# Two projection units run on scaled inputs before the shift arrives: a two-layer transformer stack on one Trainium2 core

**Profile.** How to read it: one execution, slowest core, us unless ns; L and a number is a source line. 1 busy time by engine, 2 the same in 40 slices (tenths; PEclk the granted TensorE clock), 3 DMA queues, 4 the chain that set the end, 5 groups by cost and what they waited for, 6 DMA issues and landing times.

```text
span 1620.0 us, 25097 instructions
## 1 busy us (share of the span) xinstructions
PE 1593.2 (98%) x9191; PEld 1323.2 (82%) x9191; DVE 1097.9 (68%) x1347; ACT 849.0 (52%) x1168; POOL 558.2 (34%) x886
## 2 busy tenths in 40 slices
PE   7999999999999999999999989999999999999999
PEld 4897788879877888788888978888888889888887
DVE  3888988889758765765657876555655556765554
ACT  2565533436655434576766665444544445664443
POOL 1102011000002564278964201555244643105553
PEclk9999999999999999999999999999999999999999
DMA  9976889874745765475654436656465655355652
GB/s 342 361 241 215 311 301 314 272 267 137 253 157 191 235 197 185 153 217 186 195 179 145 132 106 190 206 181 205 158 208 182 205 183 179 116 174 189 200 184 101
DMA packets 225918, 330.17 MB, mean 204 GB/s; under 512 B 10583, under 2 KB 187320, under 8 KB 225838
## 3 DMA queue, kind: packets, MB, share of 16 engines
q1 hardware_dynamic: 210480, 276.93, 52.4%
q0 software_dynamic: 14960, 52.06, 9.5%
q10 hardware_dynamic: 398, 0.11, 0.0%
HBM read 327.97 MB, written 1.09 MB: 203 GB/s over the span
## 4 chain that ended last, share of the span: by engine, by line
PE 90%; DVE 5%; ACT 2%; issue 1%; DMA 1%; SPq 0%; DVEq 0%; ACTq 0%
PE bank L2995 44%; PE bank L2719 26%; PE bank L2707 9%; PE bank L2677 3%; PE bank L2689 1%; DVE s_wL L2017 1%; PE bank L2829 1%; DMA s_late<-in_w_ada 1%; PE bank L2774 1%; PE bank L3007 1%; PE bank L2862 0%; ACT s_wH L1526 0%; PE bank L2845 0%; DVE s_x L2375 0%; DVE s_t L2360 0%
## 5 line engine op out<-in xcount | busy, mean ns | idle before, releaser
L2017 DVE TENSOR_TENSOR s_wL<-s_raw,s_wH 128x2048 fp32r<-128x2048 f32 x251 | 581.8, 2319 | 273.0 <-ACT s_wH L1526 272.3
L1526 ACT ACTIVATE s_wH<-s_raw 128x2048 fp32r<-128x2048 f32 x254 | 485.1, 1910 | 178.1 <-PE bank L2719 121.8
L237 POOL COPY s_mix<-s_mix 32x128 f32<-32x128 f32 x576 | 320.5, 556 | 378.5 <-DVE s_mix L2273 356.0
L2995 PE MATMUL bank<-s_wH,s_hH 128*128 128x512 f32 x1056 | 416.0, 394 | 3.4 <-DVE s_hL L2427 2.9
L2995 PE MATMUL bank<-s_wH,s_hL 128*128 128x512 f32 x1056 | 411.4, 390 | 0.0
L2995 PE MATMUL bank<-s_wL,s_hH 128*128 128x512 f32 x1056 | 411.2, 389 | 0.0
L2995 PEld LDWEIGHTS bank<-s_wH,s_hH 128*128 128x128 f32 x1056 | 198.2, 188 | 49.0 <-issue 5.8
L2995 PEld LDWEIGHTS bank<-s_wH,s_hL 128*128 128x128 f32 x1056 | 198.2, 188 | 41.8
L2995 PEld LDWEIGHTS bank<-s_wL,s_hH 128*128 128x128 f32 x1056 | 198.4, 188 | 40.4 <-issue 0.5
L2719 PE MATMUL bank<-s_wH,s_aH 128*128 128x512 f32 x496 | 194.3, 392 | 1.2 <-ACT s_gate L1534 1.0
L2719 PE MATMUL bank<-s_wH,s_aL 128*128 128x512 f32 x496 | 193.2, 389 | 0.0
(11 more groups left out here) (480 smaller groups left out, 2334.4 us busy)
## 6 DMA issues: line engine op xcount, KB each, us to landing
s_raw<-in_w_ffn_in SPq DMA_DIRECT2D x88, 512.0 KB, 5.0
s_raw<-in_ffn_w_gate SPq DMA_DIRECT2D x88, 512.0 KB, 3.9
s_raw<-in_ffn_w_up SPq DMA_DIRECT2D x88, 512.0 KB, 4.9
s_raw<-in_ffn_w_down SPq DMA_DIRECT2D x88, 512.0 KB, 4.2
s_late<-in_w_ada POOLq DMA_DIRECT2D x11, 2048.0 KB, 10.7
s_raw<-in_w_ffn_out SPq DMA_DIRECT2D x44, 512.0 KB, 4.4
s_late<-in_w_ada POOLq DMA_DIRECT2D x18, 1024.0 KB, 5.8
s_raw<-in_w_in_ab SPq DMA_DIRECT2D x24, 512.0 KB, 9.2
```

The costliest lines, as they stand in the source:

```text
L237: return eng_copy(dst[32 * j:32 * j + 32, :, g, :], src[32 * g:32 * g + 32, :, j, :])
L1526: A(wH[:, slot, :], raw[:, slot, :], ACT.Copy).then_inc(hi_ready, 1)
L2017: TTn(wL[:, slot, :], raw[:, slot, :], wH[:, slot, :].bitcast(F32), ALU.subtract).then_inc(lo_ready, 1)
L2995: last = mm(bank[gu_bank(name, i, tt)][:], h, w[:, k, :], start=(half == 0 and k == 0 and j == 0), stop=(half == 1 and k == 3 and j == 2), ...
```

**Old kernel.**

| | us |
|---|---|
| three runs | 1618.28, 1620.87, 1620.77; median 1620.77 |
| the profiled execution | 1621.67 |
| its span in the trace | 1620.0 |
| TensorE busy in it | 1593.2 (98%) |
| VectorE, ScalarE, GpSimd busy | 1097.9, 849.0, 558.2 |

**Task.**

```python
ada = jax.nn.silu(c) @ w_ada[l] + b_ada[l]          # 1024 -> 6 * 1024
sh1, sc1, g1, sh2, sc2, g2 = [a[:, None, :] for a in jnp.split(ada, 6, axis=-1)]
h = x * (1.0 + sc1) + sh1                            # (1, 256, 1024)
qa, ka, va, qb, kb, vb = jnp.split(h @ w_in_ab, ...) # 1024 -> 3072
```

**Patch.** The two scale pieces are now the first two (`FIRST` = (2, 3, 0, 1)). Units 0 and 1 are multiplied with x that is only scaled (`scaled`), from banks 4 and 5. Their raw weights are loaded to other places (`kept`), where they stay. When the shift pieces are in, `shifted` adds the shift to `t32` and splits it anew for unit 2 and later, and `shift_sums` and `shift_columns` multiply the shift by the kept weights. The result (`shift_col`) is the bias of the four instructions that empty the banks of units 0 and 1. Ahead of the first scores there are now 48 entries instead of 36, then 12 in step 0 and 11 in each later one. The pieces of `ADA_STEPS` start in step 2 instead of 1. GpSimd's second load of position biases moves behind its first load of a late piece. Line numbers of the order rows below are those of each kernel: L2707 is L2789 in the new one, L2017 L2070, L1526 L1540, L2829 L2913, L2051 L2104, L3185 L3286, L3198 L3299.

```diff
-TR = {n: i for i, n in enumerate(["ab", "o_ab", "ff0", "cd", ...
+TR = {n: i for i, n in enumerate(["scaled", "ab", "o_ab", "ff0", "cd", ...
-                      (mix[:, 0:2048], mix[:, 2048:4096]), (ada_raw[:, 0, 0:2048], ada_raw[:, 0, 2048:4096]))]
-        FIRST = (2, 0, 3, 1)
+                      (ada_raw[:, 0, 0:2048], ada_raw[:, 0, 2048:4096]), (ada_raw[:, 1, 0:2048], ada_raw[:, 1, 2048:4096]))]
+        FIRST = (2, 3, 0, 1)
+        kept = [[mix[:, at:at + 1024] for at in places] for places in ((1024, 3072), (4096, 5120))]
+        shiftz = diag[:].rearrange("p a (k m) -> p (a k) m", m=32)
-        LEAD, STEPS = 36, 13
+        STEPS = 13
+        def entry(l, s):
+            return 36 + 12 * s if l else 48 + 11 * s + min(s, 1)
-        ADA_STEPS = ({1: [(1, 2, 0, 4)], 2: [(1, 2, 4, 8)], 3: [(0, 2, 0, 3)], 4: [(0, 2, 3, 6)], 5: [(0, 2, 6, 8), (1, 3, 0, 1)],
-                      6: [(1, 3, 1, 5)], 7: [(1, 3, 5, 8)], 8: [(0, 3, 0, 3)], 9: [(0, 3, 3, 6)], 10: [(0, 3, 6, 8)],
+        ADA_STEPS = ({2: [(1, 2, 0, 4)], 3: [(1, 2, 4, 8)], 4: [(0, 2, 0, 4)], 5: [(0, 2, 4, 8)], 6: [(1, 3, 0, 4)], 7: [(1, 3, 4, 8)],
+                      8: [(0, 3, 0, 3)], 9: [(0, 3, 3, 6)], 10: [(0, 3, 6, 8)],
@@ SyncE
-            straight("ab", ab_units[0:1])
+            sp.dma_start(first_unit[0], ab_units[0][:, 0:4, :]).then_inc(ev("first_unit"), 16)
+            for k in (0, 2):
+                sp.dma_start(first_unit[1][:, k:k + 2, :], ab_units[0][:, 4 + k:6 + k, :]).then_inc(raw_full[0], 16)
             first_piece(1)
-            straight("ab", ab_units[0:2], 1)
+            for h in range(2):
+                sp.dma_start(kept[1][h].rearrange("p (k c) -> p k c", c=UC), ab_units[1][:, 4 * h:4 * h + 4, :]).then_inc(raw_full[1], 16)
+            straight("ab", ab_units[0:3], 2)
+            sp.wait_ge(ev("first_sum"), 1)
             first_piece(2)
-            sp.wait_ge(ev("first_sum"), 1)
+            sp.wait_ge(ev("first_sum"), 2)
             first_piece(3)
-            straight("ab", ab_units, 2)
+            straight("ab", ab_units, 3)
@@ ScalarE, mixer
-                    if u == 0:
+                    if l == 0 and it == 0 and u < 2:
+                        act_e.wait_ge(ev("first_unit"), 24)
+                        for t in range(2):
+                            if u == 0:
+                                last = A(blocks(qT[:, t, :]), backwards(bank[4][:, t * T:t * T + T]), ACT.Identity, scale=ATTN_SCALE,
+                                         bias=shift_col[:, t:t + 1])
+                            else:
+                                last = A(kT[:, t, :], bank[5][:, t * T:t * T + T], ACT.Identity, bias=shift_col[:, t + 2:t + 3])
+                        last.then_inc(proj_evac, 1)
+                    elif u == 0:
...
                 evacuate(0, 0)
-                split_py(n0 + 3)
+                if l:
+                    split_py(n0 + 3)
                 evacuate(0, 1)
+                if l == 0:
+                    split_py(n0 + 3)
                 split_py(n0 + 4)
@@ VectorE, start (ScalarE has the same two stages)
+            def scaled(h):
+                dve.wait_ge(ev("first_out"), h + 1)
+                dve.wait_ge(tr_done, 2 * h + 1)
                 for c in (4 * h, 4 * h + 1):
                     last = TS(t32[:, c, :], bank[TURN_BANK["ab"][2 * h]][:, (c % 2) * T:(c % 2) * T + T], adaC[:, 0, 8 + c:9 + c],
-                              adaC[:, 0, c:c + 1], ALU.mult, ALU.add)
+                              None, ALU.mult)
...
+            def shifted(h):
+                dve.wait_ge(ev("first_out"), h + 3)
+                dve.wait_ge(tl_ready, 2 * h + 2)
+                for c in (4 * h, 4 * h + 1):
+                    last = TS(t32[:, c, :], t32[:, c, :], adaC[:, 0, c:c + 1], None, ALU.add)
@@ TensorE, mixer and start
-                    first_half(0, 8)
-                    first_half(1, 8)
-                    dense(32, LEAD)
+                    dense(44, 48)
...
-                    dense(LEAD + 12 * s, LEAD + 12 * s + 12)
+                    dense(entry(l, s), entry(l, s + 1))
...
+            def shift_sums():
+                pe.wait_ge(ev("first_unit"), 20)
+                pe.wait_ge(ev("first_acc"), 4)
+                for u in range(2):
+                    for half in range(2):
+                        w = kept[u][half].rearrange("p (k c) -> p k c", c=UC)
+                        for j in range(4):
+                            last = mm(bank[3][32 * j:32 * j + 32, UC * u:UC * u + UC], shiftz[:, 4 * half + j, :], w[:, j, :],
+                                      start=(half == 0), stop=(half == 1), skip_group_check=True)
+                last.then_inc(ev("first_unit"), 1)
...
-            for _ in range(46):
+            for _ in range(28):
...
-            first_sums(1, (8, 0))
-            keep_busy(6, 3)
+            first_part(0, 0, 8)
+            first_sums(1, (2, 0))
+            keep_busy(6, 2)
             first_cols(1)
-            keep_busy(6, 10)
-            first_half(0, 0)
-            first_sums(2, (0, 0))
-            first_half(1, 0)
+            keep_busy(6, 8)
+            first_part(0, 8, 16)
...
-            first_sums(3, (0, 0), lambda: first_cols(2))
-            first_cols(3)
-            keep_busy(6, 4)
+            first_part(1, 0, 8, ev("first_unit"))
+            first_sums(2, (0, 0))
+            first_part(1, 8, 12)
+            first_cols(2)
+            first_part(1, 12, 16)
+            keep_busy(7, 4)
+            part(2, 2, bank[6], True, 0, 8, "ab")
...
-            keep_busy(6, 4)
+            first_sums(3, (0, 0))
+            keep_busy(7, 2)
+            first_cols(3)
+            keep_busy(7, 2)
+            shift_sums()
+            keep_busy(7, 2)
+            part(2, 2, bank[6], True, 8, 12, "ab")
+            shift_columns()
```

More of the change, by code:

```diff
@@ L45 @@
 PROJ = {"ab": 0, "cd": 12, "even": 24, "odd": 32}
-TR = {n: i for i, n in enumerate(["ab", "o_ab", "ff0", "cd", "o_cd", "ff1", "f1a", "even", "o_even", "f2a", "f1b",
+TR = {n: i for i, n in enumerate(["scaled", "ab", "o_ab", "ff0", "cd", "o_cd", "ff1", "f1a", "even", "o_even", "f2a", "f1b",
                                   "odd", "o_odd", "f2b"])}
@@ L376, in build_program @@
         idq = small[:, 456:488]
+        shift_col = small[:, 492:496]
         def power(k):
@@ L2691, in toks_unit, with part @@
                 last.then_inc(unit_used, 1)
-            def part(slot, n, dst, tokens, lo, hi, name=None):
+            def part(slot, n, dst, tokens, lo, hi, name=None, ready=None, done=None):
                 if lo == 0:
-                    pe.wait_ge(lo_ready, n + (LO0 + 1))
+                    if n:
+                        pe.wait_ge(lo_ready, n + (LO0 + 1))
+                    else:
+                        pe.wait_ge(ev("first_unit"), 18)
+                elif (n, lo) == (0, 8):
+                    pe.wait_ge(lo_ready, LO0 + 1)
                 H, L = (w[:, slot, :].rearrange("p (k c) -> p k c", k=KC) for w in (wH, wL))
@@ L2700, in part @@
                     if name and half == 0 and k % 2 == 0:
-                        pe.wait_ge(tl_ready, 4 * TR[name] + k // 2 + 1)
+                        pe.wait_ge(tl_ready, 4 * TR[ready or name] + k // 2 + 1)
                     if tokens:
@@ L2709, in part @@
                     last.then_inc(unit_used, 1)
+                elif done:
+                    last.then_inc(done, 1)
             def rows_half(slot, H, L, k0, tt, start, stop, name=None, sides=(0, 1)):
@@ L2877, in dense @@
                             pe.wait_ge(proj_evac, u0 + u + EVAC0 - 2)
-                        part((n0 + u) % RING, n0 + u, bank[4 + u % 3], u % 3 == 2, first, end, None if u else name)
+                        part((n0 + u) % RING, n0 + u, bank[4 + u % 3], u % 3 == 2, first, end, name if u == (2, 0)[l] else None)
                 def evacuated(u):
@@ L2939, in mixer @@
                     narrow(0).then_inc(ev("fd_mm"), 1)
-                    dense(16, LEAD)
+                    dense(16, entry(l, 0))
                 for s in range(STEPS):
@@ L3171, in ada_late, with first_part, shift_columns @@
                 last.then_inc(ada_mm[1], 1)
-            def first_half(u, lo):
-                part(u, u, bank[4 + u], False, lo, lo + 8, "ab")
+            def first_part(u, lo, hi, done=None):
+                part(u, u, bank[4 + u], False, lo, hi, "ab", "scaled", done)
+            def shift_sums():
[8 more added lines that the diff above has]
+                last.then_inc(ev("first_unit"), 1)
+            def shift_columns():
+                pe.wait_ge(ev("first_unit"), 22)
+                for u in range(4):
+                    last = mm(bank[0][:, 32 + u:33 + u], ada_acc[:, 0, u * P:u * P + P], ones_col, start=True, stop=True)
+                last.then_inc(ev("first_unit"), 1)
             def first_sums(i, busy, between=None):
```

97 lines of the change are left out of this document (69 added, 28 removed).

**After the run.** Slower: a run takes 0.6% more time than it did.

The changed kernel took 1629.87 us in the median of four runs (1628.05 to 1630.96), the kernel before 1620.49 in its four. The ratio is 1.006, 95% interval 1.0042 to 1.0077. On another chip the same two kernels gave 1629.51 and 1619.92, ratio 1.0056 (1.0043 to 1.0069). The profiled execution of the changed kernel took 1628.05, its span is 1626.4.

What follows compares the result with a forecast made beforehand. TensorE was taken as the bound (98% busy), VectorE nearly full beside it. Pair 5's turn 7.8 late, less 0.4 in step 12, plus 0.3 for pair 6's maxima: 7.7 on 1620.8 gives 1628.5, range 1621.5 to 1632 (0.8).

Steps and rivals of the forecast that it cites:

- The start: Loads to the shift's columns: second half of scaled x ready at 30.0, TensorE then without a break until 56.2.
- the other bound: Shift's sums in the start: 3.7 if priced by count of matmuls, against the 1.85 by columns that was taken.
- The way into step 0: ScalarE's stores and evacuations delay unit 3's copy: entry 48 at 62.5, 3.7 late, TensorE idle 3.4; first maximum 8.0 late.
- The clock: Whether 3.4 of TensorE standing still halves the clock: a fall loses 1.7; the main sum assumed none.
- the row of 162 us: Profile row at 162 to 164: TensorE idle 1.3 of 2, clock still 2.4 GHz; by it the sum is 7.7.
- that rival's sum: Rival where the clock falls as well, ahead of step 1: +9.4 to +11, 1630.2 to 1632, chance 0.14.
- VectorE: Steps to pair 5's turn: idle 2.4 ahead of pair 1's maxima, pair 5's input ready at 128.45, turn 7.8 late.
- The rival in which VectorE keeps up: Only the wait for unit 3 is left in step 0: +3.7, 1624.5, chance 0.20.
- Waits at turns: In the steps TensorE waits 3.7 in all for VectorE's normalised rows, mostly at turns of pairs 3 and 5.
- What is behind the mixer: After the steps: nothing differs, the chain is TensorE's, so none of the loss is given back.

Runs made afterwards that it cites:

- a0_changed: The changed kernel again, unedited, on another chip: 1629.51 us, ratio 1.0056 to the kernel before.
- e8_copy_before_shift: Changed kernel with ScalarE's copy of unit 3 moved ahead of its wait for the shift's columns: ratio 1.0021 to the kernel before.
- e3: Changed kernel with 14 matmuls on zeros between the first scores and entry 48: ratio 1.0042 to the kernel before.
- b1_before: The kernel before, unedited, traced a third time: first entry behind the mixer at 165.22 us.
- e2: Changed kernel with the late piece of steps 2 and 3 summed in steps 1 and 2: ratio 1.0040 to the kernel before.
- e4: Changed kernel with six entries in each of steps 0 and 1, 12 in later ones, so pair 1's scores come earlier: ratio 1.0035 to the kernel before.
- e13_fill_start: Changed kernel with 62 instead of 28 small zero matmuls ahead of unit 0's first eight entries: ratio 1.0059 to the kernel before.
- e6: Changed kernel with the last adaptive piece summed ahead of unit 2's entries and that stretch's zero matmuls gone: ratio 1.0043 to the kernel before.

**Why the prediction was right.**

The time lies 1.4 above the 1628.5 predicted, slower as forecast. By its own steps:

- **The start.** Right to a few tenths: unit 0's eight entries 19.96 (19.9), second half of scaled x 30.11 (30.0), unit 1 33.94 (34.0), the shift's sums 1.93 (1.85, not the 3.7 of the other bound), columns done at 56.23 (56.2). It is so in a trace without a fall of the clock in the start. That one can come there I had not foreseen: a0_changed has it.
- **The way into step 0.** Right: entry 48 at 62.44 (62.5), TensorE 3.29 still (3.4). VectorE's remainder ended at 62.29 (62.5). e8_copy_before_shift shows that this order of ScalarE is the cause, and that it was not necessary: ScalarE had 2.8 us to spare ahead of the shift's columns. I had read the order and its price, but not that.
- **The clock.** This is the step that failed: "by the row of 162 us 7.7". It let TensorE stand for 3.4 and kept the clock up, by the row of 162 us, and gave the fall a chance of 0.14. The clock fell in each of the six traces with the standstill of 3.29 and in the one with 2.05, and in neither of the two whose only edit closed it (e3 and e8). The measured 9.4 is that rival's sum, 7.7 + 1.7, but that it fits so well is in part luck, as the last point of this list shows. The rule of the Trainium skill, page "TensorE: Matmul & The Clock Gate", section "Part 1: The HAM clock gate", that an idle TensorE drops to half rate and comes back only behind a busy stretch, gave 9.4, and at this place the trace agrees: 3.29 idle, then 0.50, then 1.00 again at about 66. At another place it does not: in b1_before 3.21 idle were followed by 1.00. The row of 162 us, where 1.3 of 2 us were idle, was too weak a witness for 3.4.
- **VectorE.** Idle ahead of pair 1's maxima 4.31, where I had put 2.4; the 1.7 of the clock are most of the difference, and in the trace of e3_fill_wait, without them, it was 2.82. Pair 5's input was ready at 129.91 (128.45 and 1.7 make 130.15). That it is VectorE that counts there, and not the late entry 48 alone, e2 and e4 show. The rival in which VectorE keeps up, +3.7, is thereby refuted.
- **Waits at turns.** Forecast 3.7 at the turns of pairs 3 and 5. There was one of 1.87 at pair 3, and none at pair 5. In its place stood the second fall of the clock, 2 x (0.20 + 0.50 + 0.16) = 1.7 at 107 to 111, which made TensorE as late as VectorE. The sum of the two is 3.6. So a wait was turned into slow matmuls, and cost nothing more: in e2_pieces_early, without that fall, the landmark comes as long behind VectorE's normalising (44.26) as here (44.27). The fall too goes with a standstill: all seven traces with a wait of 1.87 to 1.90 at the turn of pair 3 have it, and the four variants without that wait have none.
- **What is behind the mixer.** "Nothing behind it differs" was wrong as well. The landmark is 9.1 late. Near 365 the clock took 1.7 in the trace of before and 3.4 in the changed kernel's, and at 949.85 (939.71 before) TensorE is 10.1 late. At 976.93 (970.57 before) it is 6.4 late, as at the end of the span. The 3.8 in between are the standstill of 3.20 and the fall behind it, which the changed kernel does not have. The sum has no term for either. The three traces with this attention (173.16, 175.83, and 173.17 in e13_fill_start) have the landmark 10.2 later in the mean than the three of before. So at the landmark more than 9.4 is lost, and a part of it comes back by something that I did not foresee.

What stays open is the last 3.4 us between e8_copy_before_shift and the kernel before. In e8 the first maximum is at 60.82, against 54.53, of which some 1.5 are a fall of the clock in its start. The gains of e6, e4 and e2 suggest the late start of VectorE for the rest as well, but no run isolates it. At the landmark e8's trace is 6.0 behind the first trace of before (170.02 against 164.06), more than at the end, and it too lacks the standstill near 943.

**What to carry to other kernels.**

Work that is moved ahead is worth only as much as the engine that stays the bound starts earlier. Here TensorE was 22 entries (8.1 us) ahead at 46.3 us, and 12 ahead at the first scores, while VectorE, which has little slack in the steps, began them 7.7 us later (first maximum 62.21 against 54.53). When a new value is waited for on an engine, look at what is queued behind that wait and does not need the value: one copy moved across it gave back half of the loss. And price a standstill of TensorE with its clock: from entry 48 to pair 1's scores are 8.77 with the 3.29 us of standing still filled, and 10.16 to 11.43 in the five traces that have it and the same entries behind it, so it cost 1.4 to 2.7 us more in slow matmuls.
